# Expert v rows packed for four column groups of TensorE instead of two in a PEER trunk step

**Profiler page.** The page is one execution under the profiler, slowest core; times in us unless marked ns, Lnnn a source line. Parts: engine busy times, 40 slices in busy tenths (PEclk is TensorE's granted clock), DMA queues, the critical chain, the costliest instruction groups (busy, mean ns, idle before and its releaser), DMA issues.

```text
span 2266.7 us, 19117 instructions
## 1 busy us (share of the span) xinstructions
PE 1539.8 (68%) x5562; PEld 719.4 (32%) x5562; DVE 1203.7 (53%) x3269; ACT 365.7 (16%) x897; POOL 1165.1 (51%) x1081
## 2 busy tenths in 40 slices
PE   6999869876688755665665665556556655744567
PEld 4444336554444322222232222223222222211111
DVE  1024440126666654667666776676677666664300
ACT  1002332222222110011111111111111110110000
POOL 2010000003323366677777767677677777776764
PEclk9999978888779877777778788788888778876799
DMA  9989943316545499999999999999999999999997
GB/s 327 369 287 372 349 137 102 131 47 196 194 143 174 135 361 406 345 351 349 362 348 369 355 347 345 337 358 349 359 362 330 346 350 371 337 371 394 346 359 281
DMA packets 207448, 688.65 MB, mean 304 GB/s; under 512 B 20888, under 2 KB 33080, under 8 KB 207320
## 3 DMA queue, kind: packets, MB, share of 16 engines
q0 software_dynamic: 166912, 612.40, 73.7%
q1 hardware_dynamic: 40432, 75.03, 9.5%
HBM read 682.82 MB, written 72.65 MB: 333 GB/s over the span
## 4 chain that ended last, share of the span: by engine, by line
PE 28%; issue 23%; DVE 15%; DMA 14%; POOL 14%; another core or an unknown queue 3%; ACT 2%; SPq 1%; POOLq 1%; DVEq 0%; ACTq 0%
POOL arena L524 8%; DMA XS<-in_peer_u_dram,e_all 7%; DVE XS L1223 6%; PE bank L754 6%; PE bank L871 5%; DMA arena<-in_peer_v_dram,arena 4%; POOL XS L524 4%; PE bank L857 3%; PE bank L957 3%; PE bank L936 3%; POOL PP L524 2%; DMA arena<-in_peer_u_dram,e_all 1%; PE bank L977 1%; DMA WR<-out_dram 1%
## 5 line engine op out<-in xcount | busy, mean ns | idle before, releaser
L857 PE MATMUL bank<-arena 128*64 128x512 f32 x1536 | 661.4, 778 | 288.2 <-DMA arena<-in_peer_v_dram,arena 217.5
L524 POOL DMA_INDIRECT XS<-in_peer_u_dram,e_all x384 | 418.8, 1091 | 585.2 <-DVE e_all L1205 255.0
L1223 DVE SCALAR_TENSOR_TENSOR XS<-XS,GT 128x1024 f32<-128x1024 f32 x384 | 463.2, 1225 | 260.1 <-DMA XS<-in_peer_u_dram,e_all 229.6
L524 POOL DMA_INDIRECT arena<-in_peer_v_dram,arena x384 | 447.9, 1166 | 164.9 <-issue 112.0
L857 PE MATMUL bank<-PP,arena 128*64 128x512 f32 x512 | 331.7, 780 | 250.5 <-DMA arena<-in_peer_v_dram,arena 208.6
L857 PEld LDWEIGHTS bank<-arena 128*64 128x64 f32 x1536 | 175.5, 172 | 630.8 <-issue 629.0
L593 ACT ACTIVATE XS<-bank 128x256 f32<-128x256 f32 (+1 forms) x90 | 36.3, 406 | 1002.4 <-remote 655.0
L857 PEld LDWEIGHTS bank<-PP,arena 128*64 128x64 f32 x512 | 79.7, 174 | 352.0 <-issue 259.0
L871 PE MATMUL bank<-WR,XS 128*128 128x512 f32 x320 | 157.1, 649 | 21.3 <-ACT GT L645 20.1
L1223 DVE SCALAR_TENSOR_TENSOR arena<-arena,GT 128x1024 f32<-128x1024 f32 x128 | 156.6, 1224 | 19.1 <-DMA arena<-in_peer_u_dram,e_all 12.5
L977 PE MATMUL bank<-XS,WR 128*128 128x128 f32 x1024 | 135.7, 291 | 43.5 <-issue 41.6
(11 more groups left out here) (194 smaller groups left out, 1658.5 us busy)
## 6 DMA issues: line engine op xcount, KB each, us to landing
out_dram<-in_cache_a_k_dram POOLq DMA_DIRECT2D x8, 4064.0 KB, 51.2
out_dram<-in_cache_a_v_dram POOLq DMA_DIRECT2D x8, 4064.0 KB, 51.0
WR<-in_w_in_dram SPq DMA_DIRECT2D x8, 2048.0 KB, 22.7
GT<-in_w_peer_q_dram SPq DMA_DIRECT2D x8, 1024.0 KB, 5.6
WR<-in_w_peer_q_dram SPq DMA_DIRECT2D x4, 2048.0 KB, 32.0
XS<-in_peer_u_dram,e_all POOLq DMA_INDIRECT x384
arena<-in_peer_v_dram,arena POOLq DMA_INDIRECT x384
GT<-in_x_prompt_dram SPq DMA_DIRECT2D x8, 512.0 KB
```

The lines of the kernel that those rows point to most:

```text
L524: nc.gpsimd.indirect_dma_start(dst, None, table, bass.IndirectOffsetOnAxis(ap=idx, axis=0))\
L857: last = nc.tensor.matmul(b[c][R * j:R * j + R, :], diag[v // 2 % 2][:, s % 8, :], V[V_AT[s]][:, c * CHUNK:(c + 1) * CHUNK], start=False, ...
L1223: V_.scalar_tensor_tensor(u, u, 1.0, hidden[q // TILE_Q], ALU.mult, ALU.mult, accum_out=dots[:, s // TOPK % 4, s % TOPK:s % TOPK + 1]).the ...
```

**Old kernel.**

| | before |
|---|---|
| median of 3 runs | 2288.86 us (2268.92, 2288.86, 2290.09) |
| the profiled execution's own time | 2268.69 us |
| its span | 2266.7 us, mean granted clock 0.832 |
| PE / DVE / ACT / POOL busy | 68% / 53% / 16% / 51% of the span |
| software queue (all gathers and the cache copies) | 612.40 MB, 73.7% of 16 engines' span |
| first v gather, last v gather issued | 804.2 us, 2247.5 us |

**Computes.**

```python
hn = rms_norm(h, g_ffn)                      # 512 prompt tokens and 8 sample tokens, 1024 wide, f32
q = (xn @ w_q).reshape(t, 8, 2, 128)         # product keys, top 16 of each half, top 16 of the sums
...
def expert_block(args):
    xb, eb, gb = args
    u = jnp.take(u_tab, eb, axis=0)          # 16384 experts, rows of 1024 f32
    act = jax.nn.gelu(jnp.einsum('cd,ced->ce', xb, u, preferred_element_type=jnp.float32),
                      approximate=False)
    v = jnp.take(v_tab, eb, axis=0)
    out = jnp.einsum('ce,ced->cd', (gb * act).astype(v.dtype), v, preferred_element_type=jnp.float32)
    return out.astype(xb.dtype)
```

**Change tried.** The constant `G`, slots per round, goes from 2 to 4, and `R = P // G`, tokens per column group, from 64 to 32.

```diff
@@ -40,7 +40,7 @@
 SLOT0, LAG = 31, 20
 
 
-G = 2
+G = 4
 R = P // G
 NHEADS = TILES * PH
 ROUNDS = (TILES * SLOTS + DEC) // G
```

**Outcome.** New time over old: 1.0186, so slower.

| | before | after |
|---|---|---|
| median | 2278.9 us (2263.2 to 2290.1, 4 runs) | 2320.8 us (2312.1 to 2326.6, 4 runs) |
| ratio to before | 1 | 1.0186, 95% interval 1.0104 to 1.0268 |
| profiled execution, its span | 2268.7 us, 2266.7 us | 2322.5 us, 2320.5 us |
| mean granted clock | 0.832 | 0.735 |

What follows compares the result with a forecast made beforehand. The prediction took the gathers as the bound: 20 us off for buffer release, some 3 for matrices, 2 in the tail, 10 added for copies, net about 15 off a median of 2288.9 us. Forecast 2275 us, range 2240 to 2305.

Steps and rivals of the forecast that it cites:

- What bounds the kernel: Where the change acts, the gathers bound it: DMA engines busy 93% at 344 GB/s, PE busy 122 us of 200.
- I take 20 us off for this pair: At the v buffers' release: earlier release in a backlog and later release for late rows, netted to 20 us off.
- the backlog: Where v matmuls stand in a backlog, buffers come free up to 1.7 us earlier.
- lateness: Where v rows arrive late, a quad's first two buffers come free up to two issues of 1.17 us later.
- its strongest rival: Joint release of four buffers starves the v queue; with ScalarE's copies the time is 2320 us; slower had chance 0.13.
- the rival's own term: The v queue is two issues late on a third of 128 quads, 100 us at most.
- How much TensorE saves: In v matmuls, two passes instead of four: 1.7 us less per quad, near 220 us of PE, nearly all behind gathers.
- The working: A quad's v matmuls before the change: four passes of half of 778 ns or more, some 3.5 us.
- The copies: Regrouping on ScalarE grows from 4 copies to 16: 160 us of ScalarE, 10 us counted for engines waiting behind.
- The matrices and the tail: Matrices halve, saving 22 us of VectorE, of which some 3 us count; in the tail PE saves 2 us.

**Why the prediction was wrong.**

**The main cause.** The kernel gathers v rows into a ring of 8 buffers, and TensorE handed them back two at a time; with four column groups it hands back four at a time, once the fourth row has landed. That joint release made it slower: put into the kernel before by itself, it took 2332.7 us, 1.0304 of before (1.0226 to 1.0382); with the changed kernel's layout and sixteen copies left in, but release (and matmuls) in twos again, 2258.0 us, 0.9982 (0.9946 to 1.0017). With the joint release left in and twelve buffers instead of eight for the last 80 v gathers, GpSimd's waits on TensorE there fell from 46.0 to 2.9 us and that stretch from 149.3 to 124.1 us, nearly the 122.4 of before. No run has four groups at work at once with release in twos.

**What bounds the kernel** (the prediction: the gathers, not TensorE): right. Less matmul time brought nothing in the last stretch even with the longer ring, and the time went up as soon as the gathers were held back. In the last stretch, with only v gathers left, the rate fell from 359 to 300 GB/s and the stretch grew from 122.4 to 149.3 us; GpSimd's waits on TensorE in it grew from 18.8 to 46.0 us, which is the same 27 us.

**The step that failed: "I take 20 us off for this pair".** The pair was: buffers free up to 1.7 us earlier where matmuls stand in a backlog, and up to two issues (2.3 us) later where rows arrive late. The prediction had read that v matmuls wait mostly for rows to land, and then priced the pair as if the backlog were the usual case. In the stalls after the change TensorE itself stands and waits for a row that hasn't landed, so the four buffers come free late. The 27 us of the last stretch are 1.3 us for each of its 20 quads (a quad is four slots), within the price that the prediction gave to lateness; how often it applies was judged wrong. In the traces of this kernel the long stretch from the first to the last u gather is 1602, 1603 and 1616 us in the three kernels that free two buffers at a time, and 1626, 1632 and 1634 us in the three with joint release (leaving out the one with filler): 24 us between the means, where the first three differ by 14 and the last three by 8. With the 27 us of the last stretch, less 2 us at the end, that is near 49 us lost in place of 20 us won (35 us by the traces of the two kernels alone, where the long stretch grew by 10); the medians moved by 42. The prediction named this way, joint release two issues late on a third of the quads, as its strongest rival, with 2320 us, but gave slower only a chance of 0.13, and its range ended at 2305. That the rival's figure is nearly the time measured is in part luck: it isn't worked out from the rival's own term, 100 us at most.

**How much TensorE saves.** The forecast was 1.7 us per quad, some 220 us in all. Its busy time fell by 160.6 us. The working, four passes of half of 778 ns for 3.5 us, gives 1.6 us as it is written: each matmul shows as two records that start some 0.43 us apart at 2.4 GHz, so a pass is 0.86 us, and four are 3.4; the 3.5 us holds, but not by that working. Four groups do overlap: in the changed kernel the records of four slots' matmuls start within 0.04 us of each other (at 2213.86 and 2213.89 us). The section "Part 3: Packing small matmuls" of the page "TensorE: Matmul & The Clock Gate" in the Trainium skill describes the same, matmuls of 32 columns in distinct column groups running concurrently; the trace agrees. What the forecast left out is the clock. From 1300 to 1500 us it was 0.80 before and 0.70 after, and the median record of a v matmul went from 614 ns, close to the duration at 2.4 GHz, to 1061 ns, that at 1.2 GHz; before and after:

```profile
L857 PE MATMUL bank<-arena x1536: 589/614/1117, 813.1 to 2244.9; 128*64 128x512 f32 x192
```

```profile
L857 PE MATMUL bank<-arena x1536: 589/1061/1063, 828.3 to 2298.2; 128*32 128x512 f32 x192
```

A quad of eight matmuls takes 3.9 us on two groups at 2.4 GHz (two rounds of 1.94 us), 3.6 us on four groups at 1.2 GHz and 1.9 us on four at 2.4. So where the clock was at 1.2 GHz, nearly all of the packing's gain was paid back. The same page of the Trainium skill, "What's actually happening", says that the clock is set by how busy the array has been; the runs agree as to direction: it fell to 0.64 in the last stretch, where TensorE stood for 5 to 8 us between pairs of quads, and to 0.71 in the same stretch of the unpacked kernel with joint release. By itself it isn't the cause: joint release alone was slower still while the clock in the middle stayed at 0.76 to 0.81, and with twelve buffers the last stretch was short again at a clock of 0.70. But it fell along with the stalls and lengthened them, by an estimate from the 3.6 and 1.9 us at most 17 of the 27 us in the last stretch; its share wasn't isolated.

**The copies.** Forecast: 160 us of ScalarE, 10 us of the time. Its busy time grew by 159 us; with the sixteen copies alone the kernel took 1.0031 of before (0.9991 to 1.0072), 7 us and not clear of zero. The forecast lies within that interval.

**The matrices and the tail.** Forecast: 22 us less of VectorE, 3 of which count, and 2 us less at the end. The matrices went from 689 to 424 ns, 17 us less in all, and didn't show in the time: with the layout kept and release and matmuls in twos again, the ratio was 0.9982 and not clear of 1. The end, from the last v gather on, took 16.8 us instead of 19.2; the forecast had looked only at this, and not at the 80 v gathers ahead of it, where no u gathers fill the queue.

**What isn't the change.** The profiled execution of the changed kernel was 19 us late before its first u gather. In the five experiments that moment was at 510, 514, 517, 522 and 525 us, the latest in the fastest kernel of them, so it isn't counted here.

**What to carry to other kernels.**

Where a ring of gathered buffers feeds a consumer, the number of buffers freed at a time counts against the ring's depth: work out one turn (issues, landing, consumer, release) from the timeline, above all in the last stretch, where nothing else fills the queue, and keep the release fine or lengthen the ring when the consumer's group grows. Packing matmuls on an engine that already waits for transfers has little to win (here the last stretch took 124.1 us against 122.4, even with the longer ring), and its clock may take part of the saving back (3.6 us a quad at 1.2 GHz against 1.9 at 2.4). When a prediction has named a mechanism in each direction, count from the rows which of the two cases occurs more often before netting them.

**What the runs showed of the hardware that was not expected.**

- Four groups at once together with joint release lowered the granted clock in the middle from about 0.80 to 0.67 at nearly the same rate of gathers: between 1100 and 2100 us the five windows before read 0.79, 0.80, 0.82, 0.81 and 0.76, after 0.67, 0.70, 0.67, 0.65 and 0.65. Neither the packed layout with two groups at a time (0.79, 0.76, 0.79, 0.78 and 0.72) nor joint release on two groups (0.81, 0.78, 0.78, 0.78 and 0.76) lowered it so far.
- A gather of 128 rows of 4 KB takes 0.94 us of GpSimd and some 0.30 us to the next issue, and in the last stretch after the change the last row of a quad was used 4.9 to 5.8 us after its issue had ended (five quads in a row), against 3.6 us of matmuls. This latency is the larger part of the time to a joint release.
- 3,968 small filler matmuls (7,936 records) cost TensorE 497 us busy and 324 us of idle time in front of them, and the kernel went to 1.076 of before: they weren't a cheap way to keep it busy.
